# VectorE's order in attention, and the places of a gate weight load and of transposes, in a kernel of two transformer blocks

### What does this kernel compute?

```python
q, k = apply_rope(rms_norm(q, q_norm), cos, sin), apply_rope(rms_norm(k, k_norm), cos, sin)   # 32 / 4 heads of 64
scores = where(valid, q @ k.T * 64**-0.5, -inf)                                # windows of 128
m = maximum(max(scores), sink)
p = exp(scores - m)
probs = p / (sum(p) + exp(sink - m))
x = x + (probs @ v) @ w_o
x = x + (silu(h @ w_gate) * (h @ w_up)) @ w_down                       # h = rms_norm(x)
...
proj = h @ w_in                                                        # second block
gate_pre = proj[..., 3072:3088] @ w_a2 + b_a                           # 16 gate columns
```

### What was edited?

In VectorE's list, a unit of attention now has the outputs of an earlier piece (values) and the normalisation of the probabilities (chances) ahead of the new queries' sums of squares; the first half of the rotation moves from the unit of the sums to the next one, behind the root, and the second half to the unit after that. Residual additions stand ahead of the low parts of the transposed operands. Three of the transposes of x come three units later, the key transposes one unit later, the outputs of cross-attention one unit later. The gate weights (wa) lie in another buffer (wideM, written by another step only later), are loaded 20 units before the mixer and split at its first unit, on ScalarE and VectorE.

```diff
--- before.py
+++ after.py
@@ -104,11 +104,11 @@
 
 
 FEEDS = {(0, 0): (0, 4), (0, 1): (0, 6), (0, 2): (2, 4), (0, 3): (4, 6),
-         (1, 0): (56, 2), (1, 1): (57, 6), (1, 2): (65, 2), (1, 3): (73, 6),
-         (2, 0): (324, 2), (2, 1): (325, 4), (2, 2): (331, 2), (2, 3): (337, 4),
+         (1, 0): (56, 2), (1, 1): (60, 6), (1, 2): (65, 2), (1, 3): (73, 6),
+         (2, 0): (324, 2), (2, 1): (328, 4), (2, 2): (331, 2), (2, 3): (337, 4),
          (3, 0): (501, 2), (3, 1): (503, 4), (4, 0): (505, 2), (3, 2): (507, 4), (3, 3): (509, 2),
          (4, 1): (513, 4), (4, 2): (521, 2), (4, 3): (529, 4),
-         (5, 0): (640, 6), (5, 1): (641, 4), (5, 2): (649, 6), (5, 3): (657, 4)}
+         (5, 0): (640, 6), (5, 1): (644, 4), (5, 2): (649, 6), (5, 3): (657, 4)}
 FEED_AT = {key: n for n, key in enumerate(FEEDS)}
 
 FEED_PRIOR = {(0, 2): (0, 0), (0, 3): (0, 1), (1, 2): (1, 0), (1, 3): (1, 1), (2, 2): (2, 0), (2, 3): (2, 1),
@@ -292,7 +292,7 @@
     gv = M.take("gv", [P, 2, 1024])
     sr = M.take("sr", [P, 2, 1024])
     og = M.take("og", [P, 2, 1024])
-    wa = M.take("wa", [P, 16, 16])
+    wa = wideM[:, :].rearrange("p (k n) -> p k n", n=16)
     wa2 = M.take("wa2", [17, 512])
     mask = M.take("mask", [P, 8, P], I32)
     gs = M.take("gs", [P, 32])
@@ -333,7 +333,7 @@
     QK = {MI + 24 + 8 * i + f: 4 * i + f for i in range(2) for f in range(4)}
     CQK = {U_CK + 8 + 8 * j + f: 4 * j + f for j in range(8) for f in range(4)}
     CSC = {596 + 6 * h: h for h in range(4)}
-    CPV = {601 + 8 * h: h for h in range(4)}
+    CPV = {602 + 8 * h: h for h in range(4)}
     Q = {16 + 8 * c: c for c in range(4)}
     FEED = {}
     for (n, c), (u, bank) in FEEDS.items():
@@ -390,9 +390,10 @@
         sp.dma_start(spk[:, n1:], d["pack"][:, n1:]).then_inc(s.pack2, 16)
         sp.dma_start(posi[:, :], d["pos"]).then_inc(s.pos, 16)
         for u in range(3, U_END):
+            if u == U_IN - 20:
+                sp.dma_start(wa[:, :, :], d["w_in_2"][:, 3072:3088].rearrange("(k p) n -> p k n", p=P)).then_inc(s.wa, 16)
             if u == U_IN + 6:
                 sp.wait_ge(s.unit, U_IN)
-                sp.dma_start(wa[:, :, :], d["w_in_2"][:, 3072:3088].rearrange("(k p) n -> p k n", p=P)).then_inc(s.wa, 16)
                 sp.dma_start(poolM[:, :, :, :], d["poolM"]).then_inc(s.poolM, 16)
                 sp.dma_start(wa2[0:16, :], d["w_a2_2"]).then_inc(s.wa2, 16)
                 sp.dma_start(wa2[16:17, :], d["b_a_2"]).then_inc(s.ba, 16)
@@ -802,7 +803,7 @@
                 feed(n, c, bank)
             if u in wide_at and wide_at[u]:
                 broadcast(wide_at[u])
-            if u == 11:
+            if u == 12:
                 keys()
             if u in q_turn:
                 queries(q_turn[u])
@@ -990,6 +991,7 @@
 
         def gates_high():
             act.wait_ge(s.wa, 16)
+            act.wait_ge(s.unit, MI)
             act.copy(wah[:, :, :], wa[:, :, :]).then_inc(s.wah, 1)
 
         def gates_narrow():
@@ -1208,7 +1210,7 @@
                     tile_silu(e, ch, f)
                 elif e == 1:
                     tile_high(e, ch, f)
-            if u == MI + 3:
+            if u == MI:
                 gates_high()
             if u == MI + 4:
                 gates_narrow()
@@ -1415,14 +1417,16 @@
                                     qtmp[:, :, :].rearrange("p t (h e) -> p t h e", e=64), axis=AX.X))
             own.wait()
             dve.tensor_scalar(ms, ms, 1.0 / 64, EPS, ALU.mult, ALU.add).then_inc(s.qms, 1)
-            own.mark(rotate(qraw[c % 2], qtmp, "q", 8, 0))
-
-        def query_rotate(c):
+
+        def query_first(c):
             ms = sm[:, (c % 2) * 16:(c % 2) * 16 + 16]
             dve.wait_ge(s.qrt, c + 1)
             own.mark(dve.reciprocal(ms, ms))
             own.wait()
             own.mark(dve.tensor_scalar(ms, ms, 0.125, None, ALU.mult))
+            own.mark(rotate(qraw[c % 2], qtmp, "q", 8, 0))
+
+        def query_second(c):
             rotate(qraw[c % 2], qtmp, "q", 8, 1).then_inc(s.qrope, 1)
 
         def attend(n):
@@ -1706,7 +1710,7 @@
                                   gf[:, c * 512:(c + 1) * 512], ALU.mult).then_inc(s.fy, 1)
 
         inverse_at = later(ROOT, 1)
-        q_rotate, p_values = later(Q, 1), later(ATTEND, 3)
+        q_first, q_second, p_values = later(Q, 1), later(Q, 2), later(ATTEND, 3)
         tiles1, tiles2 = later(TILES, 1), later(TILES, 2)
         gla_norm_at, gla_turn_at = later(GLA, 1), later(GLA, 3)
         m1_at, m2_at, merge_at, c_norm_at = later(MERGE, 20), later(MERGE, 24), later(MERGE, 25), later(CSC, 1)
@@ -1724,11 +1728,11 @@
             while done <= min(split_until(u) - 1, LAST) or (u >= LAST - 1 and done <= LAST):
                 low(done)
                 done += 1
+            if u in RESID:
+                residual(u, RESID[u])
             for n, c, bank in FEED.get(u, []):
                 if (n, c) != (0, 0):
                     feed(n, c, bank)
-            if u in RESID:
-                residual(u, RESID[u])
             if u in ROOT:
                 root(ROOT[u])
             if u in inverse_at:
@@ -1748,14 +1752,16 @@
                 key_rotate()
             if u == 12:
                 mask_tables()
+            if u in p_values:
+                values(p_values[u])
+            if u in ATTEND:
+                chances(ATTEND[u])
             if u in Q:
                 query_squares(Q[u])
-            if u in q_rotate:
-                query_rotate(q_rotate[u])
-            if u in ATTEND:
-                chances(ATTEND[u])
-            if u in p_values:
-                values(p_values[u])
+            if u in q_first:
+                query_first(q_first[u])
+            if u in q_second:
+                query_second(q_second[u])
             if u in TILES:
                 e, ch, which, f = TILES[u]
                 tile_sum(u, e, ch, which, f)
```

### Where does the old version spend its time?

One profiled execution on the slowest core, in us unless ns is written; L12 is line 12 of the kernel. 1 busy time (PEld: TensorE's weight loads), 2 busy tenths in 40 slices (PEclk: granted clock), 3 DMA queues, 4 the chain that ended last, 5 costly groups with the idle time before them and its releaser, 6 DMA issues.

```text
span 2784.3 us, 34701 instructions
## 1 busy us (share of the span) xinstructions
PE 2734.6 (98%) x13940; PEld 2297.5 (83%) x13940; DVE 1686.0 (61%) x2438; ACT 1372.0 (49%) x2040; POOL 0.2 (0%) x4
## 2 busy tenths in 40 slices
PE   8989999999999998999999999999999999999998
PEld 7667888888888886888888888888888888888886
DVE  6666566556655664474555655544568756775676
ACT  6665544444434454445444544444455544553554
POOL 0000000000000000000000000000000000000000
PEclk9999999999999999999999999999999999999999
DMA  6324666666666666768696555554566566656654
GB/s 224 114 91 129 183 186 189 191 188 184 186 197 182 189 179 163 161 157 173 190 190 195 203 183 182 188 161 143 181 181 198 188 198 178 195 179 204 183 188 144
DMA packets 256994, 495.54 MB, mean 178 GB/s; under 512 B 17201, under 2 KB 18481, under 8 KB 256322
## 3 DMA queue, kind: packets, MB, share of 16 engines
q1 hardware_dynamic: 256834, 493.33, 60.1%
HBM read 491.17 MB, written 2.10 MB: 177 GB/s over the span
## 4 chain that ended last, share of the span: by engine, by line
PE 95%; ACT 2%; DVE 2%; DMA 1%; SPq 0%; issue 0%; ACTq 0%; DVEq 0%
PE ps L445 29%; PE ps L433 15%; PE ps L435 15%; PE ps L434 15%; PE ps L446 15%; PE ps L423 1%; PE ps L512 1%; ACT whi L857 1%; PE ps L615 1%; PE ps L676 1%; PE ps L532 1%; PE ps L657 0%; DMA raw<-in_w_in 0%; ACT sS L946 0%; DVE sS L1459 0%
## 5 line engine op out<-in xcount | busy, mean ns | idle before, releaser
L857 ACT CAST whi<-raw 128x1024 fp32r<-128x1024 f32 x920 | 965.4, 1050 | 1259.3 <-PE ps L435 635.1
L1273 DVE TENSOR_TENSOR wlo<-raw,whi 128x1024 fp32r<-128x1024 f32 x920 | 1121.5, 1221 | 689.8 <-ACT whi L857 688.6
L445 PE MATMUL ps<-XA,whi 128*128 128x512 f32 x1792 | 633.4, 399 | 0.0
L445 PE MATMUL ps<-XC,whi 128*128 128x512 f32 x1664 | 588.4, 399 | 0.0
L446 PE MATMUL ps<-XA,wlo 128*128 128x256 f32 x1792 | 502.9, 281 | 0.0
L446 PE MATMUL ps<-XC,wlo 128*128 128x256 f32 x1664 | 467.3, 281 | 0.0
L445 PEld LDWEIGHTS ps<-XA,whi 128*128 128x128 f32 x1792 | 336.7, 188 | 83.4
L433 PE MATMUL ps<-whi,XB 128*128 128x512 f32 x960 | 377.3, 393 | 0.0
L445 PEld LDWEIGHTS ps<-XC,whi 128*128 128x128 f32 x1664 | 312.7, 188 | 77.7
L435 PE MATMUL ps<-whi,XB 128*128 128x512 f32 x960 | 374.3, 390 | 0.0
L434 PE MATMUL ps<-wlo,XB 128*128 128x512 f32 x960 | 374.2, 390 | 0.0
(11 more groups left out here) (225 smaller groups left out, 1899.1 us busy)
## 6 DMA issues: line engine op xcount, KB each, us to landing
raw<-in_w_up SPq DMA_DIRECT2D x176, 512.0 KB, 3.8
raw<-in_w_in SPq DMA_DIRECT2D x128, 512.0 KB, 5.1
raw<-in_ffn_w_gate SPq DMA_DIRECT2D x88, 512.0 KB, 3.8
raw<-in_ffn_w_up SPq DMA_DIRECT2D x88, 512.0 KB, 3.8
raw<-in_ffn_w_down SPq DMA_DIRECT2D x88, 512.0 KB, 3.7
raw<-in_w_down SPq DMA_DIRECT2D x88, 512.0 KB, 3.7
raw<-in_w_ckv SPq DMA_DIRECT2D x64, 512.0 KB, 4.1
raw<-in_attn_w_qkv SPq DMA_DIRECT2D x40, 512.0 KB, 4.0
```

The lines of the kernel that those rows point to most:

```text
L445: pe.matmul(ps[:, b, :], whi[:, i, j, c], both, start=w.begin and j == 0, stop=False)
L857: act.copy(whi[:, u % NSPL, :, :], raw[:, u % NRAW, :, :]).then_inc(s.hi, 1)
L1273: dve.tensor_tensor(wlo[:, u % NSPL, :, :], raw[:, u % NRAW, :, :], whi[:, u % NSPL, :, :].bitcast(F), ALU.subtract).then_inc(s.lo, 1)
```

### How fast was the old version?

| | |
|---|---|
| median of 3 runs (lowest to highest) | 2785.18 us (2785.09 to 2785.83) |
| profiled execution, its span | 2785.57 us, 2784.3 us |
| TensorE (PE) busy | 2734.6 us, 98% of the span |
| VectorE (DVE), ScalarE (ACT) busy | 1686.0 us (61%), 1372.0 us (49%) |
| a matmul of 128x512 on line 445, mean | 399 ns |
| TensorE's granted clock over the span | 0.993 of full speed |
| the same from 98 to 102 us (attention) and from 1074 to 1076 us (gate product) | 0.50 |
| from 108 to 116 us, and from 1078 to 1092 us | 1.00 |

### Did it help?

Run time went down by 0.95%.

The changed kernel takes 2758.86 us (median of 4 runs, 2758.81 to 2758.94) against 2785.44 us before: 26.6 us less, a ratio of 0.9905 with a 95% interval of 0.9887 to 0.9922. The profiled execution has a span of 2757.5 us.

The account below looks back on a forecast made before the run. The prediction took TensorE, busy for 98% of the span, to bound the kernel. Gate product 11.5, transposes and residuals 3.4, keys 1 and attention 6 summed to 22 us less, so 2763 us, range 2750 to 2771.

Parts of the forecast that it names:

- TensorE bounds the kernel: Whole kernel: TensorE is busy 98% of the span; only its idle and the half-clock stretches behind longer idles can be regained.
- The gate product, 11.5 us forecast: Mixer's start: splitting the gate weights ahead of the large block's cast removes the 9.9 us wait; some 2 us half-clock besides.
- Transposes, residuals and keys, 4.4 us forecast: Transposes three units later with residuals first: most of 3.6 us (3.4 in the sum); keys one unit later: about 1 us.
- Attention, 6 us forecast: Attention's waits on VectorE's output rows, 15.1 us: little expected; three rounds gain 1 to 3 us each, about 6 us together.
- The other side, 2792 us: Query transposes delayed about 6 us in each of three rounds, gate's wait returning: ends near 2792 us; slower was given 0.02.

Follow-up runs that it names:

- the other places alone: Kernel before with only three transposes three units later, residuals first, key transposes and cross-attention's outputs one unit later: 2778.70 us, ratio 0.9976.

### Why was the prediction right, and where its reasons were not?

The forecast was 22 us less, 2763 us; the kernel became 26.6 us faster, 2758.9 us. The main cause is the removal of TensorE's idle time, and of the half-clock time behind it, at three kinds of places, and the largest is the gate product: with the gate weights' part alone (loaded 20 units earlier into another buffer, split into high and low parts at the mixer's first unit) the kernel took 2773.2 us, 12.2 us less.

- **TensorE bounds the kernel, so only its idle and half-clock time can be given back.** Right: TensorE's waits fell by about 20 us, and its busy time by another 6.6 us, though it does the same matmuls.
- **The gate product, 11.5 us forecast.** Right in size (12.2 us), and right that no new wait would come. The step that failed is its cause. The forecast said that "the 9.9 us wait is not for the gate weights' own load", but for the cast of a large weight block ahead of their split, which is late "behind 2.5 MB of other loads". The wait did end with that cast, but 8 of the 20.2 us after which the block was cast were due to the gate weights' own load, 128 KB in pieces of 64 bytes, which stood first in the same queue. With only that load moved 20 units ahead, and the split left behind the block, 10.3 of the 12.2 us were saved: the block was cast 12.2 us after the loads began, and the wait fell to 1.9 us. The place of the split, which the forecast took for the cause, is worth the other 1.9 us. That the right size came out of a wrong cause was luck: the change moved both the load and the split.
- **Transposes, residuals and keys, 4.4 us forecast.** The waits named did vanish, but the term was mis-sized: these places alone, with cross-attention's, brought 7.0 us, where all their waits add up to 5.6. In the profile of that run 1.2 us were gained in attention and at the gate product, which it left alone and where less ran at half clock; the rest of the difference stays open.
- **Attention, 6 us forecast.** The forecast said that the 4.1 us wait for VectorE's output rows moves two units on and stays at 3 to 4 us, and that each of three rounds gains 1 to 3 us. Right in the mechanism and near in size: 7.2 us with attention's part alone. The wait did move two units on, and is 2.6 us there, with 0.8 us a unit earlier. Of the 7.2 us only 4 are idle; 3.1 us are busy time that fell, as less of attention ran at half clock, which the forecast named at its start but did not price here. What it did not separate is order and rotation: VectorE's order alone gave 5.8 us, and spreading the rotation over three units added 1.4 us between medians whose ranges overlap. VectorE has little room left in these units: in the changed kernel it idles for 0.4 us between 95 and 111 us, and with the rotation one unit further the 2.6 us waits became waits of 3.4 us for the queries, and the kernel took 2765.8 us.
- **The other side, 2792 us.** It had the later rotation delay the query transposes by 6 us in each of three rounds, and the gate's wait return at the weight block behind the other loads. The rotation does hold TensorE up once it is late enough (3.4 us a round in the run just named); in the change as made that wait is 1.1 us, once. The wait for the weight block did not come.

### What carries over to other kernels?

A wait that ends with one load landing may be the fault of another load ahead of it in the queue: read what the queue moved in that stretch, and in what packets, before blaming the engine's order. On an engine that works its list in order, put what another engine is waiting for first and the long work that nobody needs yet last; then look where that work lands, since the wait moves with it. When several small waits are taken away, look for the half-clock stretches behind them as well.

### What did the runs show of the hardware?

- A load of 128 KB in 64-byte pieces cost the queue far more than its size: it landed 11.4 us after its issue, the issues of two loads behind it, of 2 KB and 512 KB, took 3.48 and 2.95 us (0.32 and 0.57 us without it), and the 512 KB weight block behind all of them was cast about 8 us later than without it. The DMA engines were busy for 34.3% of that stretch, and for 97.8% without it. Twenty units ahead, in the feed-forward layer, the same load took 10.5 us to land and TensorE did not wait at all.
- The granted clock answered the same idle differently: after 0.82 and 2.56 us of idle it fell to 0.50 (1.2 GHz) in the first and third rounds of the changed kernel, and stayed at 1.00 in the second. After a single idle of 2.9 us it fell in all three rounds of the kernel with VectorE's order alone. It also differed where attention's code and its waits of 4.1 us were those of before: from 98 to 116 us it was 0.84 before, 0.91 with the gate weights' part alone and 0.92 with the other places alone, and in the run with the gate weights' part alone attention was 0.8 us shorter with its code unchanged. So up to about a microsecond of a part's gain need not come from its edit. The two kernels that had attention's part, or its order, alone spread over 3.2 and 4.0 us in ten runs each.
